# Two-layer hybrid encoder: probabilities of head pairs 0 to 5 turned in 32x32 blocks by VectorE and put in place through a DRAM scratch array

## Chip, core and metric

One core of one Trainium2 chip. The metric is the time on the device for one execution, in microseconds (us); lower is better. All data is float32. A product of two float32 matrices is made of three passes of TensorE: each operand is split into a high part (rounded to `fp32r`) and a low part (what is left), and high x high, high x low and low x high are summed.

## What is computed

```python
def hybrid_layer(x, w_in, ...):                 # two layers, SEQ 1024, D_MODEL 2048
    h = jnp.einsum('bsd,de->bse', x, w_in)
    a_v, a_gate, b_q, b_k, b_v, b_gate, c_q, c_k, c_v, c_gate = jnp.split(h, _split_points(), axis=-1)
    a_out = pool_mixer(a_v, a_group_w, a_scale) * jax.nn.silu(a_gate)
    b_out = swa_sink_attention(b_q, b_k, b_v, b_sinks) * jax.nn.silu(b_gate)
    c_out = chunk_relbias_attention(c_q, c_k, c_v, c_rel_bias) * jax.nn.silu(c_gate)
    y = jnp.einsum('bse,ed->bsd', jnp.concatenate([a_out, b_out, c_out], axis=-1), w_out)
    return _layer_norm(DEEPNORM_ALPHA * x + y, ln_gain, ln_bias)

# B: 16 heads of 64 on 2 key heads; a chunk of 64 queries sees its own chunk and the one before
s = jnp.einsum('bnqhgd,bnkhd->bnhgqk', qc, kb) * (B_HEAD_DIM ** -0.5)
p = jax.nn.softmax(jnp.concatenate([s, sink], axis=-1), axis=-1)[..., :-1]
o = jnp.einsum('bnhgqk,bnkhd->bnqhgd', p, vb)
```

## The kernel before

The work is four **steps** (`it`): two layers, each in two halves of 512 positions. A step has a part for the branches A and C (`pair`), the **B stage**, and the output projection. Everything is written by hand: each engine has its own program, and they meet at semaphores. An engine runs its program strictly in order, so an instruction that waits holds all that stand behind it.

**Weights.** The weights come in units of 128 rows x 512. For each unit SP loads `raw` (`load_unit`), ScalarE copies its high part `wh` (`split`), GpSimd subtracts to get the low part `wl`, and TensorE multiplies (`project`, 12 products of 512 columns). The ring has four slots. ScalarE's `slot(s)` splits unit s + 3 once TensorE has finished unit s - 1; SP loads unit s once GpSimd has finished with unit s - 4.

**B stage.** Eight pairs of heads ("tiles") go through in turn, two to a round (`two_tiles`), with 16 units of weights to a round: units 0 to 7 go with the even tile (g = 0, probabilities in `prob`), units 8 to 15 with the odd one (g = 1, in `odd_scores`). Rounds are three; tile 6 goes with the last eight units and tile 7 with the output projection. The 8 chunks of a tile are handled in two groups of four (`u` = 0, 1; "four 0" and "four 1"), each a 128 x 512 array. For one tile, in order:

- TensorE, `b_scores`: the scores of both fours after unit 0 (even) or 8 (odd), high and low parts side by side in PSUM.
- ScalarE, `b_low_part`: copies the low parts; VectorE, `b_max`: adds them, takes each row's negated maximum.
- ScalarE, `b_exp`: the exponentials and their sums; VectorE, `b_normalise`: divides.
- TensorE, `b_transpose`: turns the four 128x128 blocks of a four against `ident` into PSUM, after unit 4 and after half of unit 5.
- ScalarE, `b_hi` and VectorE, `b_lo`: the high and low part of the turned block, into `pt`, from PSUM.
- TensorE, `b_attend`: `pt` x `bv` after half of unit 7; a four needs its `b_lo`.
- ScalarE, `b_low_rows` and VectorE, `b_add`: fold the parts of the result into `att`; later `b_product` (times the gate), ScalarE's `mix_hi` and VectorE's `mix_lo` make a row of the mix.

Between these VectorE also rotates the queries of later tiles (`rotate`, `rotated_query`) and opens gates (`gate_ready`).

Of the kernel before, what the change touches and what calls it, by code (L numbers as in the profile page):

```python
# [36 lines left out]
P = 128  # L37
# [17 lines left out]
TWOS = B_TILES // 2  # L55
C_KEYS = 640
# [47 lines left out]
def build(nc, x, x_t, wall, a_gw, a_scale, sinks, rel_rev, ln_gain, ln_bias, rope_cos, rope_sin,  # L104
          pool_coef, pool_inv, out):
    with ExitStack() as ctx:
# [17 lines left out]
        rel_d = nc.dram_tensor("bias_row_scratch", (DEPTH * 8, TZ), F32, kind="Internal").ap()  # L124
        tz_d = nc.dram_tensor("bias_rows_scratch", (DEPTH * 8, P * TZ), F32, kind="Internal").ap()
# [196 lines left out]
        b_pv = sem("b_pv")  # L322
        b_low_ok = sem("b_low_ok")
# [69 lines left out]
        def _(sp):  # L393
            sp.sem_inc(res_out, 16)
            sp.sem_inc(turned_out, 16)

# [11 lines left out]
            def turned_values(it, p, part):  # L408

                sp.wait_ge(vt_ok, p + ((C_PAIRS + 1) * it + 1))  # L410
                for i in range(2 * part, 2 * part + 2):
                    for m in range(4):
                        sp.dma_start(vals[32 * m:32 * (m + 1), :].rearrange("a (d i b) -> a d i b", i=4, b=32)[:, :, i, :],  # L413
                                     tmp[32 * i:32 * (i + 1), :].rearrange("a (d m b) -> a d m b", m=4, b=32)[:, :, m, :]
                                     ).then_inc(vals_in, 16)

# [43 lines left out]
            for it in range(STEPS):  # L460
                with sp.Fori(0, C_PAIRS) as p:
                    for s in range(U_C):
# [12 lines left out]
                        if s == 10:  # L475

                            sp.wait_ge(bias_ok, p + (C_PAIRS * it + 1))
                            if it:
                                sp.wait_ge(rope_ok, (B_TILES + 1) * it)
                                sp.wait_ge(bt_full, 2 * B_TILES * it)  # L480
# [43 lines left out]
                with sp.Fori(0, TWOS - 1) as t:  # L524
                    for s, first in enumerate((8, 12, 20, 16)):
                        for q in range(4):
                            load_unit(it, t * (2 * U_B) + (B0 + U_B + 4 * s + q), q, t * (2 * U_B) + (B0 + first + q))
                for s in range(U_B):
                    load_unit(it, O0 - U_B + s, s % RING)
                if it + 1 == STEPS:  # L530
                    break
                with sp.Fori(0, 2) as m:
                    for s in range(2 * U_N):
                        load_unit(it, m * (2 * U_N) + (O0 + s), s % RING)
                        for gg in range(8):
# [4 lines left out]
                            sp.wait_ge(bt_full, 2 * B_TILES * (it + 1))  # L540
# [47 lines left out]
        def _(pe):  # L588
# [65 lines left out]
            def b_scores(it, v, g):  # L654
# [5 lines left out]
                pe.wait_ge(b_read, v * 2 + (2 * B_TILES * it + 1 + last_pair))  # L660
                for c in range(CHUNKS):
                    if c == 4:
                        pe.wait_ge(b_read, v * 2 + (2 * B_TILES * it + 2 + last_pair))
# [29 lines left out]
            for it in range(STEPS):  # L693
# [83 lines left out]
                def two_tiles(t, first):  # L777
# [7 lines left out]
                    b_scores(it, t * 2, 0)  # L785
                    for s in range(1, 4):
                        quarter(s)
# [3 lines left out]
                    quarter(4)  # L791
                    b_transpose(it, t * 2, 0, 0)
                    quarter(5, range(0, 2))
                    b_transpose(it, t * 2, 0, 1)
                    quarter(5, range(2, 4))
                    quarter(6)
                    quarter(7, range(0, 2))
                    b_attend(it, t * 2, 0)
                    quarter(7, range(2, 4))
                    pe.wait_ge(gate_ok, t * 2 + (MIXES * it + 2 * C_PAIRS + 2))  # L800
                    quarter(8)
                    b_scores(it, t * 2 + 1, 1)
                    for s in range(9, 12):
                        quarter(s)
                    pe.wait_ge(rope_raw, t * 2 + (ROTS * it + 4))
                    quarter(12)
                    b_transpose(it, t * 2 + 1, 1, 0)
                    quarter(13, range(0, 2))
                    b_transpose(it, t * 2 + 1, 1, 1)
                    quarter(13, range(2, 4))  # L810
                    quarter(14)
                    quarter(15, range(0, 2))
                    b_attend(it, t * 2 + 1, 1)
                    quarter(15, range(2, 4))
# [10 lines left out]
                b_scores(it, v, 0)  # L825
                for s in range(1, 4):
                    gate_unit(s)
# [3 lines left out]
                gate_unit(5, range(0, 2))  # L831
                b_transpose(it, v, 0, 1)
                gate_unit(5, range(2, 4))
# [96 lines left out]
        def _(act):  # L930
# [76 lines left out]
            def b_low_part(it, v, g):  # L1007
# [3 lines left out]
                else:  # L1011
                    act.wait_ge(bt_full, v * 2 + (2 * B_TILES * it - 2 * g))
                for u in range(2):
# [13 lines left out]
            def b_hi(it, v, g, fours=range(2)):  # L1027
                for u in fours:
                    act.wait_ge(bt_full, v * 2 + (2 * B_TILES * it + u + 1))
                    copy(b_pth[:, u, :, :], b_sc[g][:, u, :, :]).then_inc(bt_hi, 1)  # L1030

# [15 lines left out]
            for it in range(STEPS):  # L1047
# [110 lines left out]
                def two_tiles(t, first):  # L1158
# [4 lines left out]
                    if first:  # L1163
# [7 lines left out]
                        copy(v_cols[:, HD:HD + HALF], v_bank).then_inc(vt_ok, 1)  # L1171
                    slot(1)
                    b_low_part(it, t * 2, 0)
                    if first:
# [3 lines left out]
                        copy(bv[:, :, :, 0:HD], vn_bank).then_inc(vh_ok, 1)  # L1178
                    b_exp(it, t * 2, 0, 0)
                    slot(2)  # L1180
                    b_exp(it, t * 2, 0, 1)
                    slot(3)
                    if not first:
# [3 lines left out]
                    tanh_gate(0)  # L1187
                    slot(5)
                    b_hi(it, t * 2, 0)
                    if not first:  # L1190
                        mix_hi(t * 2 + (nb + 2 * C_PAIRS), t * 2 + (MIX_B - 1))
                    slot(6)
                    slot(7)
                    b_low_rows(it, t * 2, 0)
                    slot(8)
                    slot(9)
                    b_low_part(it, t * 2 + 1, 1)
                    b_query(it, t * 2 + 2, 0)
                    slot(10)
                    b_exp(it, t * 2 + 1, 1, 0)  # L1200
                    slot(11)
                    b_exp(it, t * 2 + 1, 1, 1)
                    slot(12)
                    slot(13)
                    b_hi(it, t * 2 + 1, 1)
                    b_query(it, t * 2 + 3, 1)
                    slot(14)
                    slot(15)
# [675 lines left out]
```

## Time and profile before

| | |
|---|---|
| Time, median of 3 runs | 2834.49 us (2831.67 to 2835.14) |
| Profiled execution, span | 2832.5 us |
| TensorE (PE) busy | 2814.1 us (99%) |
| TensorE weight loads (PEld) | 2357.2 us (83%) |
| VectorE (DVE) busy | 1769.6 us (62%) |
| ScalarE (ACT) busy | 1301.8 us (46%) |
| GpSimd (POOL) busy | 1273.5 us (45%) |
| DMA, mean | 133 GB/s |
| Granted TensorE clock | 9 tenths or more in all 40 slices |

The profiled execution is given by its span, first instruction to last, which lies 2.0 us under the median of the runs. "Busy" of TensorE overlaps from product to product: a product of 512 columns is shown as 0.39 us, while one starts every 0.23 us. Where a helper such as `lo` or `copy` records an instruction, all its uses carry the helper's line (L1339, L932), and the tile's name tells them apart.

### The profile page before, as it was taken

The numbers are of one execution on the slowest core, as the hardware profiler recorded it, in microseconds if no ns is written. First come the engines' busy times: TensorE is split into PE (matmuls) and PEld (weight loads), VectorE is DVE, ScalarE is ACT, GpSimd is POOL, SyncE is SP. The second block draws the span as 40 slices with busy tenths as digits, with TensorE's granted clock in tenths as the row PEclk, the third lists the DMA queues.
The fourth block names the chain that finished last, engine by engine and source line by source line (L and its number), as shares of the span: only waits on it lengthen the run. The fifth ranks groups of instructions, "written<-read, shape, count | busy, mean of one in ns | idle before, by whom it ended". The sixth has DMA issues, their size and how long they took to land.

```text
span 2832.5 us, 45484 instructions
## 1 busy us (share of the span) xinstructions
PE 2814.1 (99%) x13348; PEld 2357.2 (83%) x13348; DVE 1769.6 (62%) x2946; ACT 1301.8 (46%) x2695; POOL 1273.5 (45%) x926
## 2 busy tenths in 40 slices
PE   9999999999999999999999999999999999999998
PEld 7888888888888888888888888888888888888886
DVE  5555578723777777873266666896137766678625
ACT  4444456523444445653244444654235444456521
POOL 4444444444444434444454444444444444344441
PEclk9999999999999999999999999999999999999999
DMA  6444323355555533235565553334564444323442
GB/s 201 129 127 120 101 86 86 94 178 180 173 166 161 150 94 86 85 95 180 172 188 170 169 167 93 86 85 123 160 209 131 132 149 148 89 84 83 136 157 102
DMA packets 293620, 377.08 MB, mean 133 GB/s; under 512 B 123360, under 2 KB 131584, under 8 KB 289792
## 3 DMA queue, kind: packets, MB, share of 16 engines
q1 hardware_dynamic: 289712, 359.86, 42.8%
q10 hardware_dynamic: 3792, 15.73, 1.4%
q8 instruction: 66, 1.08, 0.2%
q14 instruction: 50, 0.41, 0.0%
HBM read 320.94 MB, written 53.50 MB: 132 GB/s over the span
## 4 chain that ended last, share of the span: by engine, by line
PE 97%; DVE 1%; issue 1%; SPq 0%; DMA 0%; ACTq 0%; POOL 0%; ACT 0%; POOLq 0%; DVEq 0%
PE acc L590 68%; PE sc L590 18%; PE pv L590 9%; PE sc L638 2%; PE sc L675 1%; SPq L413 0%; DMA first_x<-in_x_t 0%; DMA raw<-in_wall 0%; ACTq L1062 0%; PE sc L613 0%; DVE last_sums L1803 0%; POOL wl L1306 0%; DVE last_sums L1802 0%; SPq L456 0%; SPq L405 0%
## 5 line engine op out<-in xcount | busy, mean ns | idle before, releaser
L1306 POOL TENSOR_TENSOR wl<-raw,wh 128x512 fp32r<-128x512 f32 x920 | 1272.8, 1387 | 1515.3 <-ACT wh L932 1513.9
L932 ACT ACTIVATE wh<-raw 128x512 fp32r<-128x512 f32 x920 | 576.5, 631 | 1061.7 <-PE acc L590 720.2
L590 PE MATMUL acc<-xh,wh 128*128 128x512 f32 x2624 | 1034.8, 394 | 1.8 <-DVE xl L1339 1.8
L590 PE MATMUL acc<-xl,wh 128*128 128x512 f32 x2624 | 1023.6, 390 | 0.0
L590 PE MATMUL acc<-xh,wl 128*128 128x512 f32 x2624 | 1023.4, 390 | 0.0
L590 PEld LDWEIGHTS acc<-xh,wl 128*128 128x128 f32 x2624 | 493.1, 188 | 105.7
L590 PEld LDWEIGHTS acc<-xh,wh 128*128 128x128 f32 x2624 | 493.7, 188 | 98.2 <-DVE xl L1339 2.3
L590 PEld LDWEIGHTS acc<-xl,wh 128*128 128x128 f32 x2624 | 494.1, 188 | 94.7
L1339 DVE TENSOR_TENSOR xl<-prob,xh 128x512 f32 x48 | 55.8, 1163 | 233.6 <-ACT xh L932 233.6
L590 PE MATMUL sc<-wh,mixh 128*128 128x512 f32 x496 | 193.5, 390 | 0.1
L590 PE MATMUL sc<-wl,mixh 128*128 128x512 f32 x496 | 193.0, 389 | 0.0
L590 PE MATMUL sc<-wh,mixl 128*128 128x512 f32 x496 | 193.0, 389 | 0.0
L1339 DVE TENSOR_TENSOR pt<-sc,pt 128x512 fp32r<-128x512 f32 (+3 forms) x192 | 120.0, 663 | 83.6 <-ACT pt L932 82.6
L932 ACT ACTIVATE pt<-sc 128x512 fp32r<-128x512 f32 (+3 forms) x192 | 104.1, 577 | 82.1 <-PE sc L675 43.8
L984 ACT ACTIVATE prob<-sc,nmax 128x640 f32<-128x640 f32 (+4 forms) x128 | 84.8, 663 | 70.8 <-DVE nmax L1392 69.1
L590 PEld LDWEIGHTS sc<-wh,mixh 128*128 128x128 f32 x496 | 93.1, 188 | 19.5 <-POOL wl L1306 0.5
L590 PEld LDWEIGHTS sc<-wh,mixl 128*128 128x128 f32 x496 | 93.1, 188 | 19.5
L590 PEld LDWEIGHTS sc<-wl,mixh 128*128 128x128 f32 x496 | 93.1, 188 | 19.1
L590 PE MATMUL acc<-wh,mixh 128*128 128x512 f32 x256 | 100.0, 391 | 0.0
L590 PE MATMUL acc<-wh,mixl 128*128 128x512 f32 x256 | 99.7, 389 | 0.0
L590 PE MATMUL acc<-wl,mixh 128*128 128x512 f32 x256 | 99.7, 389 | 0.0
L590 PE MATMUL pv<-wh,mixh 128*128 128x512 f32 x240 | 93.4, 389 | 0.0
(220 smaller groups left out, 3598.5 us busy)
## 6 DMA issues: line engine op xcount, KB each, us to landing
raw<-in_wall SPq DMA_DIRECT2D x920, 256.0 KB, 2.7
res_scratch<-res ACTq DMA_DIRECT2D x12, 1024.0 KB, 4.0
res<-res_scratch SPq DMA_DIRECT2D x12, 1024.0 KB, 4.9
res<-in_x SPq DMA_DIRECT2D x8, 1024.0 KB, 7.4
x_scratch<-res SPq DMA_DIRECT2D x8, 1024.0 KB, 5.2
x_t_scratch<-turned SPq DMA_DIRECT2D x128, 64.0 KB, 2.5
prob<-x_t_scratch SPq DMA_DIRECT2D x32, 256.0 KB, 2.8
res<-x_scratch SPq DMA_DIRECT2D x8, 1024.0 KB, 6.0
```

What stands on the lines that cost most here:

```text
L590: return nc.tensor.matmul(o, lhsT, rhs, start=start, stop=stop)
L638: last = nc.tensor.transpose(sc[h][:, cs], prob[:, h, cs], ident[:])
L675: last = nc.tensor.transpose(b_sc[g][:, u, c, :], probs(v, g)[:, u, c, :], ident[:])
L932: return nc.scalar.activation(o, i, ACT.Copy, scale=scale)
L984: nc.scalar.activation(prob[:, h, c0:C_KEYS], sc[h][:, at:at + C_KEYS - c0], ACT.Exp, bias=nmax[:, h, 0:1], accum_out=psums[:, h, 0:1]).th ...
L1306: nc.gpsimd.tensor_tensor(wl[:, s, :], raw[:, s, :], wh[:, s, :].bitcast(F32), ALU.subtract).then_inc(w_lo, 1)
L1339: return V.tensor_tensor(o, whole, hi.bitcast(F32), ALU.subtract)
```

## The change

For tiles 0 to 5 of each step TensorE no longer turns the probabilities. VectorE turns each 32x32 block in place at the end of `b_normalise`; SP stores the four in four pieces to a scratch array in DRAM, so that the blocks change places, and loads it back into the same buffer; ScalarE and VectorE then take the high and low part from there. The attend of an even tile moves from half of unit 7 to half of unit 9, that of an odd tile from half of unit 15 to half of unit 1 of the next round. The two fours of the scores are computed in two places, after units 0 and 2 (8 and 10). Tiles 6 and 7 are still turned by TensorE.

```diff
+        prob_d = nc.dram_tensor("b_prob_scratch", (2, 4 * P, P), F32, kind="Internal").ap()
...
+            def store_prob(it, v, g, u):
+                sp.wait_ge(prob_in[u], v * 16 + (16 * TURNED * it + 16))
+                sp.wait_ge(bs_prob, v * 2 + (2 * B_TILES * it + u + 1))
+                for r in range(4):
+                    sp.dma_start(prob_d[u].rearrange("(j b) q -> b j q", b=32)[:, :, 32 * r:32 * (r + 1)],
+                                 (b_prob, odd_prob)[g][32 * r:32 * (r + 1), u, :, :].rearrange("b c (m a) -> b (c m) a", a=32)
+                                 ).then_inc(prob_out[u], 16)
+            def load_prob(it, v, g, u):
+                sp.wait_ge(prob_out[u], v * 64 + (64 * TURNED * it + 64))
+                sp.dma_start((b_prob, odd_prob)[g][:, u, :, :], prob_d[u].rearrange("(c k) q -> k c q", k=P)
+                             ).then_inc(prob_in[u], 16)
+            def turned_prob(it, v, g, s):
+                if s == 3:
+                    store_prob(it, v, g, 0)
+                if s == 5:
+                    load_prob(it, v, g, 0)
+                    store_prob(it, v, g, 1)
+                if s == 7:
+                    load_prob(it, v, g, 1)
...
+                            if 4 * s + q < 8 and not first_two:
+                                turned_prob(it, t * 2 - 1, 1, 4 * s + q)
+                            if 4 * s + q >= 8:
+                                turned_prob(it, t * 2, 0, 4 * s + q - 8)
                             load_unit(it, t * (2 * U_B) + (B0 + U_B + 4 * s + q), q, ...)
...
+            def b_turned_hi(it, v, g, fours=range(2)):
+                for u in fours:
+                    act.wait_ge(prob_in[u], v * 16 + (16 * TURNED * it + 32))
+                    if not (isinstance(v, int) and v + it == 0):
+                        act.wait_ge(b_pv, v * 2 + 2 * B_TILES * it)
+                    copy(b_pth[:, u, :, :], probs(v, g)[:, u, :, :]).then_inc(bt_hi, 1)
...
-                    V.tensor_tensor(probs(v, g)[:, u, :, :], probs(v, g)[:, u, :, :], r, ALU.mult).then_inc(bs_prob, 1)
+                    last = V.tensor_tensor(probs(v, g)[:, u, :, :], probs(v, g)[:, u, :, :], r, ALU.mult)
+                    if turn:
+                        V_(last)
+                        both = probs(v, g)[:, u, :, :].rearrange("p c k -> p (c k)")
+                        last = V.transpose(both, both)
+                    last.then_inc(bs_prob, 1)
...
-                    lo(b_ptl[:, u, :, :], b_sc[g][:, u, :, :], b_pth[:, u, :, :]).then_inc(bt_lo, 1)
+                    lo(b_ptl[:, u, :, :], (probs(v, g) if turned else b_sc[g])[:, u, :, :], b_pth[:, u, :, :]).then_inc(bt_lo, 1)
```

SP, first round of a step: its DMAs from the weights of the first round on; `wall` holds the weights. First before, then after.

```order
L521 DMA brope<-in_rope_sin 128x512
L405 DMA raw<-in_wall 128x512 [waits w_lo] x8
L524 UNCONDITIONAL_BRANCH
L524 ISA
L405 ISA [waits w_lo]
L405 DMA raw<-in_wall 128x512
```

```order
L411 DMA raw<-in_wall 128x512 [waits w_lo] x19
L428 DMA b_prob_scratch<-prob 32x16x32 [waits bs_prob,prob_in0]
L428 DMA b_prob_scratch<-prob 32x16x32 x3
L411 DMA raw<-in_wall 128x512 [waits w_lo] x2
L435 DMA prob<-b_prob_scratch 128x4x128 [waits prob_out0]
L428 DMA b_prob_scratch<-prob 32x16x32 [waits bs_prob,prob_in1]
L428 DMA b_prob_scratch<-prob 32x16x32 x3
L411 DMA raw<-in_wall 128x512 [waits w_lo] x2
L435 DMA prob<-b_prob_scratch 128x4x128 [waits prob_out1]
L411 DMA raw<-in_wall 128x512 [waits w_lo] x4
```

Before, nothing but weight loads stood here. Now the stores and loads of the even tile stand between the loads of units 11 to 15: four 0 is stored ahead of unit 11 (the nineteenth load behind the eight of the first queries is unit 10), its load back and the store of four 1 are ahead of unit 13, the second load back ahead of unit 15.

ScalarE, first round of a step, from the exponential of four 1 of the even tile on (`wh<-raw` is the split of a weight unit). First before, then after.

```order
L1022 ACTIVATE prob,psums<-prob,nmax 128x128 x4
L932 ACTIVATE wh<-raw 128x512 [waits w_used,w_raw2]
L932 ACTIVATE wh<-raw 128x512 [waits w_used,w_raw3]
L956 ACTIVATE gate0<-acc0 128x512 [waits w_used]
L932 ACTIVATE wh<-raw 128x512 [waits w_used,w_raw0]
L932 ACTIVATE pt<-sc0 128x4x128 [waits bt_full] x2
L932 ACTIVATE wh<-raw 128x512 [waits w_used,w_raw1]
L932 ACTIVATE wh<-raw 128x512 [waits w_used,w_raw2]
L932 ACTIVATE av<-pv 64x512 [waits b_fold,b_pv]
```

```order
L1059 ACTIVATE prob,psums<-prob,nmax 128x128 x4
L969 ACTIVATE wh<-raw 128x512 [waits w_used,w_raw0]
L969 ACTIVATE wh<-raw 128x512 [waits w_used,w_raw1]
L969 ACTIVATE pt<-prob 128x4x128 [waits prob_in0]
L969 ACTIVATE wh<-raw 128x512 [waits w_used,w_raw2]
L969 ACTIVATE wh<-raw 128x512 [waits w_used,w_raw3]
L969 ACTIVATE pt<-prob 128x4x128 [waits prob_in1]
L969 ACTIVATE wh<-raw 128x512 [waits w_used,w_raw0]
L969 ACTIVATE odd_scores_55<-sc1 128x512 [waits bs_full,bt_lo]
L969 ACTIVATE av<-pv 64x512 [waits b_fold,b_pv]
```

The exponential of four 1 has moved behind the tanh of `gate0`, and each copy into `pt` now waits for a DMA (`prob_in0`, `prob_in1`) with splits of weight units directly behind it.

VectorE, first round, from the normalising of four 1 of the even tile to its second `b_lo`, after the change.

```order
L1488 TENSOR_TENSOR prob<-prob,rinv 128x512 [waits dve_step]
L1492 STREAM_TRANSPOSE prob<-prob 128x512 [waits dve_step]
L1393 TENSOR_TENSOR pt<-prob,pt 128x4x128 [waits bt_hi]
L1539 SCALAR_TENSOR_TENSOR s1<-acc1,brope 128x512 [waits bq_ok,w_used]
L1540 STREAM_SHUFFLE s0<-acc1 128x512
L1542 SCALAR_TENSOR_TENSOR s0<-s0,brope 128x512 [waits rope_raw]
L1543 TENSOR_TENSOR s0<-s0,s1 128x512 [waits dve_step]
L1393 TENSOR_TENSOR pt<-prob,pt 128x4x128 [waits bt_hi]
L1474 TENSOR_TENSOR odd_scores_55<-sc1,odd_scores_55 128x512 [waits b_part]
```

The turn is new, and the two `b_lo` (`pt<-prob,pt`) read SBUF alone and stand on either side of a rotation; the first maximum of the odd tile is behind them.

## Rows read from the trace of the kernel before

**Rows 1.** The page, part 1: busy time of each engine.

```profile
PE 2814.1 (99%) x13348; PEld 2357.2 (83%) x13348; DVE 1769.6 (62%) x2946; ACT 1301.8 (46%) x2695; POOL 1273.5 (45%) x926
```

**Rows 2.** Waits: total us, times, longest.

```profile
PEld sc L590 <- DVE pt L1339: 0.3, 2, 0.2
```

**Rows 3.** TensorE in order of time: start us, us, operation.

```profile
441.12 0.60 PE L675 MATMUL sc<-ident,odd_scores 128*128 128x128 f32 x4
441.47 0.48 PE L590 MATMUL acc<-xh,wh 128*128 128x512 f32 x1
441.79 0.39 PE L590 MATMUL acc<-xl,wh 128*128 128x512 f32 x1
442.02 0.40 PE L590 MATMUL acc<-xh,wl 128*128 128x512 f32 x1
...
465.78 0.60 PE L675 MATMUL sc<-ident,prob 128*128 128x128 f32 x4
```

**Rows 4.** One round: span, busy PE, PEld, DVE, ACT, POOL, clock, DMA.

```profile
426.10:475.40 49.30, 49.30 (x241) 41.40 (x240) 43.97 (x71) 30.24 (x76) 22.61 (x16) 1.00 0.31 86
```

**Rows 5.** Groups by shape: busy us, mean ns, idle before.

```profile
L1306 POOL TENSOR_TENSOR wl<-raw,wh 128x512 fp32r<-128x512 f32 x920 | 1272.8, 1387 | 1515.3 <-ACT wh L932 1513.9
...
L1339 DVE TENSOR_TENSOR xl<-prob,xh 128x512 f32 x48 | 55.8, 1163 | 233.6 <-ACT xh L932 233.6
...
L1339 DVE TENSOR_TENSOR pt<-sc,pt 128x512 fp32r<-128x512 f32 x80 | 52.1, 683 | 28.9 <-ACT pt L932 28.7
```

**Rows 6.** Two tiles' VectorE instructions: shortest, median, longest ns.

```profile
L1431 DVE TENSOR_TENSOR mx<-psums,esink x64: 154/1144/1260, 361.2 to 2657.4; 128x4 f32<-128x4 f32 x64
...
L1510 DVE STREAM_TRANSPOSE turned<-res x32: 668/671/715, 742.0 to 1677.4; 128x512 f32<-128x512 f32 x32
```

**Rows 7.** The page, part 6: KB each, median us to landing.

```profile
x_t_scratch<-turned SPq DMA_DIRECT2D x128, 64.0 KB, 2.5
prob<-x_t_scratch SPq DMA_DIRECT2D x32, 256.0 KB, 2.8
```

**Rows 8.** SP in order of time, four stores behind each other.

```profile
755.59 1.99 SPq L436 DMA_DIRECT2D x_t_scratch<-turned  x4
```

**Rows 9.** ScalarE in order of time, an odd tile and an exponential.

```profile
441.31 0.63 ACT L932 ACTIVATE wh<-raw 128x512 fp32r<-128x512 f32 x1 [2.09 <-PE acc L590]
...
443.57 0.60 ACT L932 ACTIVATE pt<-sc 128x512 fp32r<-128x512 f32 x1 [1.14 <-PE sc L675]
...
458.35 0.30 ACT L1020 ACTIVATE esink<-nmax,sink 128x4 f32<-128x4 f32 x1 [2.62 <-DVE nmax L1425]
...
460.10 0.62 ACT L932 ACTIVATE wh<-raw 128x512 fp32r<-128x512 f32 x1
```

**Rows 10.** GpSimd in order of time.

```profile
442.02 1.29 POOL L1306 TENSOR_TENSOR wl<-raw,wh 128x512 fp32r<-128x512 f32 x1 [1.43 <-ACT wh L932]
```

**Rows 11.** VectorE in order of time, first rows of its pieces.

```profile
444.06 0.69 DVE L1480 SCALAR_TENSOR_TENSOR s<-acc,brope 128x512 f32<-128x512 f32 x1
...
446.78 1.28 DVE L1339 TENSOR_TENSOR pt<-sc,pt 128x512 fp32r<-128x512 f32 x2
...
448.20 0.69 DVE L1339 TENSOR_TENSOR bq<-s,bq 64x512 fp32r<-64x512 f32 x1
...
450.84 1.38 DVE L1446 TENSOR_TENSOR av<-pv,av 64x512 f32<-64x512 f32 x2
452.26 0.85 DVE L1454 TENSOR_TENSOR att<-av 64x256 f32<-64x256 f32 x2
...
456.45 0.69 DVE L1420 TENSOR_TENSOR prob<-sc,prob 128x512 f32<-128x512 f32 x1
...
458.22 0.68 DVE L1420 TENSOR_TENSOR prob<-pv,prob 128x512 f32<-128x512 f32 x1
...
461.00 1.25 DVE L1431 TENSOR_TENSOR mx<-psums,esink 128x4 f32<-128x4 f32 x1
...
462.50 0.69 DVE L1434 TENSOR_TENSOR prob<-prob,rinv 128x512 f32<-128x512 f32 x1
```

## What I predicted

> **What bounds the kernel now.** I read the page's busy line first: TensorE is busy 99% of the span, VectorE 62% [rows 1]. So TensorE's time is the kernel's time, unless something makes it wait. The list of waits says that nothing does in the B stage: its wait for the split probabilities (`pt`) is 0.3 us in all [rows 2]. Then TensorE's order of time: a plain product of 512 columns starts 0.23 us after the one before. A group of four probability turns starts at 441.12, the product behind it at 441.47, the next at 441.79, the third at 442.02: 0.90 us where two plain spacings are 0.45, so **a group costs 0.45 us**. From the group at 441.12 (first of an odd tile) to that at 465.78 (first of the next even tile) half a round of two tiles takes 24.66 us, with two groups in it [rows 3]. Last the windows: over a whole round VectorE, 62% on average, is busy 43.97 of 49.30 us [rows 4]. The average hides that this engine is nearly full exactly where work is added to it.
>
> **What is removed.** 2 groups x 6 tiles x 4 steps = 48 groups x 0.45 = 21.6 us of TensorE. The scores now stand in two places of a tile, 28 more breaks; a break costs between nothing and the 0.1 us that the turns' group loses behind it (0.32 in place of 0.23 [rows 3]), so 0 to 2.8 us, taken as 1.3. Net 20.3 us, 5.1 a step. Half a round without a wait would be 24.66 - 0.90 + 0.05 = 23.8 us. This is all the change can give.
>
> **What is added off TensorE.** For each four blocks one VectorE turn of 128x512, 0.67 us: the same operation on `res` takes 0.668 to 0.715 over 32 of them [rows 6]. The low part (`b_lo`) now reads `prob` in SBUF beside `pt`, where it read PSUM. Such a subtraction with PSUM takes 0.68 on average, one with two SBUF inputs 1.16 (`xl<-prob,xh`) [rows 5], so 0 to 0.5 us more. The reason is seen in the 128x4 addition, shortest 0.154 us, median 1.144: it stands still while GpSimd makes a `wl` (1.39 us, 16 a round) [rows 5, 6]. I call that a hold, 1.0 us. Then four stores and a load on SP. The nearest rows are the stores of turned tiles, 64 KB each in the same pieces of 32 numbers: four are issued in 1.99 us, so 0.4 to 0.5 each, and one lands 2.5 us after its issue; a 256 KB load lands after 2.8 [rows 7, 8], taken although its runs are longer (512 numbers against 128). I keep 0.4 us to either side of each landing for the bounds.
>
> The Trainium skill (DMA: Bandwidth & Descriptors, Anatomy of one DMA) gives a DMA 2.0 us and its bytes over 436 GB/s, fitted to another issuing path; an estimate by it is 2.6 us for the load, and the sum below would be about 8 us less. The Trainium skill (VectorE: DVE Perf Modes, The three transpose paths and the rules behind it) sends a 128x128 turn to TensorE wherever PSUM will do, which speaks against the change; it prices a 128x128 in 32x32 blocks at 311 ns in bf16, an estimate of 1.24 us for four against the 0.67 in the row, and by it the sum would be some 18 us more.
>
> **Where the path goes now.** Before, TensorE turned the blocks itself and attended two units later. Now from the end of a tile's second exponential (E for an even tile, F for an odd one) to its second attend (e, o) everything goes through SP, whose stores and loads are tied to the weight loads between them, each of which waits for GpSimd's `wl` four units back, which waits for ScalarE. I add up four hops of this loop.
>
> *E to e.* ScalarE's next `wh` 0.63, GpSimd 1.39, SP issues the raw load of unit 12 (0.4) and the load of four 0, it lands 2.8; ScalarE, which stood at that wait, copies `pt` 0.60 and only then splits unit 10 (0.63), GpSimd 1.39, raw load 0.4, load of four 1 lands 2.8, copy 0.60, `b_lo` 0.68: 12.3, and nine hand-overs of 0.08 (ScalarE's `wh` ends 441.94, GpSimd starts 442.02) [rows 5, 7, 9, 10]. **13.0 us.** The store of four 1 (VectorE done about E + 2, landed about E + 7) hides behind this.
>
> *e to F.* The copy of the new low part 0.4 after e, `b_max` 1.7, `b_add` twice 2.3 (1.38 + 0.85 and gaps), normalise 1.2 (2.19 as shown, with a hold of 1.0), the turn 0.7, `b_max` 1.6, exponential 1.75 (458.35 to 460.10) [rows 6, 9, 11]: 11.95, and one hold. **12.9.**
>
> *F to o.* VectorE's two operations of `rotated_query` (0.7 each) began with the exponential and end 0.4 before F, `rotate` 2.7, normalise 1.2, turn 0.7, one hold: the block is ready at F + 5.2. Four stores, the last issued 1.6 later, landed 2.5 after that: 9.3. Load 2.8, copy 0.60, `b_lo` 0.68 [rows 5 to 9, 11] and three hand-overs: **13.6.**
>
> *o to E.* As e to F, with `b_product` and `mix_lo` (0.7 each) between: 13.4, and one to two holds: **14.9.**
>
> What has to be met is 23.8 us from attend to attend. o to e is 14.9 + 13.0 = 27.9, so TensorE waits 4.1; e to o is 12.9 + 13.6 = 26.5, so it waits 2.7. A round then takes 54.4, longer than the 49.3 of now. Per step: the first tile has no attend before it (wait 0.3), three odd ones 8.1, two more even ones 8.2, and tile 6, still turned by TensorE, gets its second block late by 1.8 (it is needed 13.7 us after the attend of tile 5: the rest of unit 1, units 2 to 5, one four of scores, one group). 18.4 waited, 5.1 saved, 13.3 lost; four steps, **+53 us**. The profiled execution's span is 2832.5, 2.0 under the median of the runs; on the median, 2834.5 + 53 = 2888.
>
> The rest costs nothing: ScalarE's copies keep their number. The weights' halves have this cover: unit 8, the tightest, is made by E + 2.1 (0.63 and 1.39), and TensorE, which leaves o and asks for unit 8 after 18.7 us of its own work, is there at E + 3.8. Were ScalarE later by 1.7 us there, each further one would be lost twice a round.
>
> **Rivals.**
> 1. *All hidden.* The tile has 47.5 us a round and every hop shrinks into it: 2834.5 - 20 = 2814. Against it: without one hold and with landings of 2.4 the hops are 11.9, 11.95, 12.2 and 13.3, 49.4 in all. Chance 0.08.
> 2. *Holds are rare and DMAs quick* (those hops): waits of 1.4 and 0.4 a time, 4.0 a step, 1.1 under what is saved: 2834.5 - 4.5 = 2830. VectorE as a plain bound without the chain says about the same: 43.97 + 4 x 0.67 + 4 x 0.48 = 48.6 a round against 47.5. It decides at a round of 49.3. Chance 0.15, on both sides of the 0.2%.
> 3. *SP's queue starves the weights.* Four times 2 us of issue and 2,048 more small pieces a group, TensorE waiting for `wl` and not for `pt`. For it: SP is in order and a store waits for VectorE with a weight load behind. Against: ScalarE needs a raw unit four units after the one before it in its slot, 4 x 24.66 / 8 = 12.3 us, of which split, `wl`, issue and landing take 0.63 + 1.39 + 0.4 + 2.8, so 7 us are over. If each of the 48 groups added 1.5 us to the above: 2960. Chance 0.07.
> 4. *The forecast*, 0.70. Its own range is hops of 0.5 us less or 1 more each: waits change by 1 down or 2 up, five and a half times a step: 2866 to 2932.
>
> Range 2822 to 2925: from between rivals 1 and 2 to the forecast's upper end. A measurement of this kernel can tell about 0.2% (5.7 us). Faster 0.17 (rival 1, and half of 2), same 0.06, slower 0.77.
>
> **What would show it.** In the changed profile: `DVE pt` as releaser of TensorE, some 18 us a step, at the attends alone and not at `wl`; rounds of about 54 us in the windows; ScalarE waiting for the loads of `prob` and `odd_scores`; the turn at 0.67; loads landing near 2.8 us; VectorE waiting for `pt` copies. It would be wrong if attends start without a wait (the store and load land sooner, or holds are rarer), or if TensorE waits for `wl` first.

## The result and the profile after

The changed kernel takes **2900.1 us**, median of 4 runs (2898.9 to 2904.2), against 2834.3 for the kernel before (2831.7 to 2835.1): a ratio of **1.0239, 95% interval 1.0228 to 1.0251**. It is 65.8 us slower; the forecast was 53.5 slower, 2888. The profiled execution has a span of 2897.1 us.

First the page's line of busy times:

```profile
PE 2817.7 (97%) x13156; PEld 2351.2 (81%) x13156; DVE 1780.5 (61%) x2994; ACT 1300.3 (45%) x2695; POOL 1276.8 (44%) x926
```

Against [rows 1] 192 matmuls are gone and the busy time of TensorE is no smaller. The list of waits (total us, times, longest) says where it now stands; before there was one such line, of 0.3 us [rows 2]:

```profile
ACT pt L969 <- DMA prob<-b_prob_scratch: 91.9, 24, 4.6
PEld sc L630 <- DVE pt L1393: 59.3, 26, 5.4
ACT pt L969 <- DMA odd_scores<-b_prob_scratch: 56.7, 24, 5.0
PE sc L630 <- DVE pt L1393: 54.1, 24, 5.2
...
PE sc L714 <- DVE prob L1488: 4.8, 4, 1.2
...
PE acc L630 <- POOL wl L1360: 0.2, 1, 0.2
```

The lines of PE and PEld are the same 24 attends seen from the engine's two queues, and are not added. TensorE waits for `pt`, ScalarE for the two loads, and TensorE waits for a weight (`wl`) but once, 0.2 us. The 59.3 us at the attends are 14.8 a step; with the 1.2 of tile 6 (`prob`) that is 16, where the forecast had 18.4. But a step grew by 16.9 us (see the hops below) although 5.1 were saved, so 22 are lost. The other 6 a step are about what TensorE lost by a lower clock: its granted clock is 0.990 on average, 0.998 before, and 0.8% of the span is 23 us. Now one round, from the second attend of an even tile to the next, in windows (us, then busy PE, PEld, DVE, ACT, POOL, granted clock, DMA share, GB/s):

```profile
377.58:432.32 54.74, 51.02 (x224) 42.00 (x224) 45.63 (x75) 30.23 (x77) 22.17 (x17) 0.94 0.46 116
```

It lasts 54.74 us against 49.30 [rows 4]; the eight such rounds of the kernel last 54.7 to 57.0, mean 55.9. Forecast: 54.4. The clock in the round shown is 0.94. The new operations, from the transfers (KB each, median us to landing) and from the tile's rows (shortest, median, longest ns):

```profile
b_prob_scratch<-prob SPq DMA_DIRECT2D x96, 64.0 KB, 2.6
prob<-b_prob_scratch SPq DMA_DIRECT2D x24, 256.0 KB, 3.1
b_prob_scratch<-odd_scores SPq DMA_DIRECT2D x96, 64.0 KB, 1.9
odd_scores<-b_prob_scratch SPq DMA_DIRECT2D x24, 256.0 KB, 3.2
```

```profile
L1492 DVE STREAM_TRANSPOSE prob<-prob x24: 711/712/718, 357.9 to 2646.3; 128x512 f32<-128x512 f32 x24
```

The loads take 3.1 and 3.2 us where [rows 7] gave 2.8, the turn 0.71 where [rows 6] gave 0.67. Last, one odd attend, TensorE in order of time:

```profile
401.40 0.74 PE L630 MATMUL pv<-pt,bv 128*128 128x256 f32 x4 [0.32 <-DVE pt L1393]
404.64 1.22 PE L630 MATMUL sc<-pt,bv 128*128 128x256 f32 x4 [2.51 <-DVE pt L1393]
405.66 0.63 PE L630 MATMUL acc<-xh,wh 128*128 128x512 f32 x1
406.09 0.63 PE L630 MATMUL acc<-xl,wh 128*128 128x512 f32 x1
```

The first half of the attend (`pv`) goes nearly at once, the second (`sc`, four 1) waits 2.51 us. Behind it the products start 0.43 us apart and not 0.23, which the section on the hardware comes back to.

**The hops.** With E and F the end of a tile's second exponential and e and o its second attend, as in the prediction, the eight full rounds give, as means: E to e 13.5 (13.0 forecast), e to F 13.4 (12.9), F to o 13.8 (13.6), o to E 15.2 (14.9): 55.9 against 54.4. From a step's first scores to those of tile 7 it took 175.5 us in each step before, and takes 190.6, 191.9, 194.4 and 192.6 now: +16.9 a step on average, where +13.3 was forecast.

### The profile page after: what moved, and what is told of

Its sections match the earlier page's. It is cut to its first block and busy times, and to the rows that moved or that the text cites. A ratio compares the mean times of both kernels' runs of the same rounds, so it can differ in the third digit from the quotient of the medians.

```text
span 2897.1 us, 45012 instructions
## 1 busy us (share of the span) xinstructions
PE 2817.7 (97%) x13156; PEld 2351.2 (81%) x13156; DVE 1780.5 (61%) x2994; ACT 1300.3 (45%) x2695; POOL 1276.8 (44%) x926
## 2 busy tenths in 40 slices
DMA packets 420342, 402.27 MB, mean 139 GB/s; under 512 B 225504, under 2 KB 258304, under 8 KB 416512
## 5 line engine op out<-in xcount | busy, mean ns | idle before, releaser
L1393 DVE TENSOR_TENSOR pt<-sc,pt 128x640 fp32r<-128x640 f32 (+4 forms) x144 | 88.8, 656 | 69.2 <-ACT pt L969 68.2
L969 ACT ACTIVATE pt<-sc 128x640 fp32r<-128x640 f32 (+4 forms) x144 | 75.7, 572 | 51.1 <-PE sc L678 38.3
```

The source lines that it names most:

```text
L969: return nc.scalar.activation(o, i, ACT.Copy, scale=scale)
L1393: return V.tensor_tensor(o, whole, hi.bitcast(F32), ALU.subtract)
```

## Experiments

All were run beside the kernel before (medians 2833.4 to 2834.2). The ratio is to that kernel's time in the same session, with its 95% interval. Those without the transfers, the turn or the pieces of the store do not put the blocks in their places.

### 1. No stores and loads

```diff
             def turned_prob(it, v, g, s):
-                if s == 3:
-                    store_prob(it, v, g, 0)
...
+                pass
...
-                    act.wait_ge(prob_in[u], v * 16 + (16 * TURNED * it + 32))
+                    act.wait_ge(bs_prob, v * 2 + (2 * B_TILES * it + u + 1))
```

> The changed kernel without the stores to the scratch array and the loads back; ScalarE waits for the end of VectorE's turn instead. It leaves out that the blocks change places, so the probabilities stay turned block by block. Theory, the loop through SP and the DMAs: from the end of a second exponential to the second attend 13.6 us (even) and 13.8 us (odd) become about 4.6 and 6.3, attend to attend needs 19.8 and 19.7 of the 23.8 us that TensorE's own work takes, no attend waits, and the time is that of before less what was taken from TensorE: about 2814 us. Rival, VectorE full by its sheer work: it still has 48.6 us to do in a round of 47.5, so TensorE waits about 1 us a round and a half in each step: about 2825 us, rounds of 48.6. Rival, the scores in fours and the later attends cost by themselves: 2835 or more.

2843.0 us (2840.2 to 2844.4), ratio 1.0031 [1.002, 1.0043]. One round of it in windows, and its wait at the attends:

```profile
452.02:501.81 49.79, 47.99 (x224) 39.88 (x224) 47.34 (x76) 30.08 (x77) 23.16 (x16) 1.00 0.28 84
```

```profile
PE sc L624 <- DVE pt L1387: 20.4, 21, 1.8
```

The transfers cost 57 us, the greater part of the loss. But without them the kernel is still not faster, and my expectation (2814, no attend waits) was wrong. This round is 49.8 us (the eight have a mean of 50.1), of which VectorE is busy 47.3, and it waits for only 0.6; the rest are the small gaps between its instructions. The hops did not fall to the 4.6 and 6.3 us that I had named: E to e is 10.0 and F to o 12.1, because VectorE has other work in its program between the turn and the second `b_lo`. So with the turn VectorE alone, in its order, needs more than the 47.5 us that TensorE would. That is the plain bound of rival 2 of the prediction (48.6 against 47.5), with less busy time than I had counted and gaps of 1.9 us a round that I had not. The time alone would also fit the last rival above (the new order costs by itself, 2835 or more); experiment 2 tells them apart by the attends, which do not wait there.

### 2. The new order alone, and neither transfers nor turn

The first kernel lets TensorE turn the blocks again, after units 6 and 7 (14 and 15), in the changed order of scores and attends; turn, stores and loads are out (of the diff only the even tile is shown). The second is experiment 1 and has a one-column copy in place of the turn.

```diff
-                    for s in range(4, 8):
-                        quarter(s)
+                    for s in range(4, 7):
+                        quarter(s)
+                    b_transpose(it, t * 2, 0, 0)
+                    quarter(7)
+                    b_transpose(it, t * 2, 0, 1)
...
```

```diff
-                        last = V.transpose(both, both)
+                        last = V.tensor_copy(sq2[:, 0:1], rinv[:, n, 0:1])
```

> The changed kernel's order (scores in fours, attends 1.5 to 2 units later), but TensorE turns the probabilities as before, after units 6 and 7 (even) and 14 and 15 (odd); no turn on VectorE, no scratch array. Theory, turn and transfer are what costs: VectorE has its old work, attends start without a wait, and the time is that of before plus up to 3 us for the breaks: 2834 to 2838 us. Rival, the new order costs by itself: attends wait for VectorE here too, 2850 us or more.

> The changed kernel without the DMAs of the scratch array and without VectorE's turn. It leaves out the turning altogether. Theory, without the DMAs VectorE's row of work is the loop (49.8 us a round measured): four turns of 0.7 less bring it to 47.0, under TensorE's 47.5, and only the first attends wait a little: 2814 to 2820 us. Rival, the waits left without the DMAs come from the order in which VectorE and ScalarE take turns, not from the amount: 2835 us or more.

2841.7 us (2839.3 to 2845.2), ratio 1.0029 [1.002, 1.0039], and 2823.4 (2822.6 to 2824.2), ratio 0.9961 [0.9947, 0.9975]. Both are some 5 us above the middle of what I expected, and the same wait says why. It is tile 6, which TensorE still turns, in the new order; with the order alone none of the 24 attends of tiles 0 to 5 waits. The rows are of the order alone, then of the kernel without turn and transfers:

```profile
PE sc L708 <- DVE prob L1488: 5.1, 4, 1.3
```

```profile
PE sc L708 <- DVE prob L1482: 5.0, 4, 1.3
```

A step takes 177.15 us with the order alone, 1.7 more than before. 1.3 is this wait, so all breaks of a step together cost 0.2 to 0.4: counted from start to start, a lone four of scores loses about 0.02 us to the products behind it. Without turn and transfers a step is 172.57: 2.9 less than before, and 5.4 of turns saved less 1.3 of tile 6, 1.1 at the attends (4.2 us in all) and the breaks is 2.6 to 2.8. So TensorE's saving was priced rightly; and in this order, even with turn and transfers free, 10 us (0.4%) is all there is to gain.

### 3. The turn and the store, one at a time

```diff
-                for r in range(4):
-                    sp.dma_start(prob_d[u].rearrange("(j b) q -> b j q", b=32)[:, :, 32 * r:32 * (r + 1)],
-                                 (b_prob, odd_prob)[g][32 * r:32 * (r + 1), u, :, :].rearrange(...)
-                                 ).then_inc(prob_out[u], 16)
+                sp.dma_start(prob_d[u].rearrange("(c k) q -> k c q", k=P), (b_prob, odd_prob)[g][:, u, :, :]
+                             ).then_inc(prob_out[u], 16)
...
```

> The changed kernel with VectorE's 128x512 turn (0.7 us) replaced by a copy of one column; stores and loads stay. It leaves out the turn inside the blocks. Theory, the loop: of the hops from attend to attend the one from an even to an odd attend loses two turns (1.4 us), the one from an odd to an even attend one (0.7 us; its second turn is hidden behind the load of the first four), so 3 x 1.4 + 2 x 0.7 = 5.6 us a step, 22 us in all: about 2878 us. Rival, VectorE full by its work: four turns a round and none hidden, 2.8 us a round, 6.5 us a step, and the waits for the loads vanish with them: about 2874 us or less. Rival, the DMAs alone set the time: no change, 2900 us.

> The changed kernel with the four stores of runs of 32 numbers replaced by one store of the same 256 KB in runs of 128 numbers. It leaves out that the blocks change places. Theory, the loop: the store of the second four is landed about 2.8 us after its start and not 4.1; this is on the path only in the odd tile (in the even one the load of the second four waits for a weight load that is later than the store), so 1.4 us x 3 x 4 = 17 us: about 2883 us. Rival, the small pieces crowd the DMA engines and slow the weight loads and the loads back everywhere: both kinds of hop fall by 2 us or more, 2850 us or less. Rival, stores are hidden: 2900 us.

Without the turn (the one-column copy of above): 2890.1 us, ratio 1.0202 [1.0185, 1.0219], 10 less than the change, half of what I expected. Its hops are 13.5, 13.0, 13.8 and 14.2: taking the turn out gives 0.4 us in e to F and 1.0 in o to E, and nothing in F to o, where the expectation had counted it. There the load of four 1 still goes out at F + 8.8, for F + 9.0 with the turn. With one store in place of four: 2902.1, ratio 1.0242 [1.0225, 1.0259], no difference, where I had expected 2883. SP in order of time in its first odd tile:

```profile
398.36 0.38 SPq L427 DMA_DIRECT2D b_prob_scratch<-odd_scores  x1
400.18 2.05 SPq L411 DMA_DIRECT2D raw<-in_wall  x2
402.27 0.43 SPq L433 DMA_DIRECT2D odd_scores<-b_prob_scratch  x1
```

The store costs 0.38 us of SP and not 2, and the load back goes out no sooner: the two weight loads ahead of it are issued at 400.18 and end at 402.23, and the load follows at 402.27. The forecast's path for F to o, where the landed store is what the load waits for, is not the only one. In the changed kernel's first odd tile, with F at 390.95, it is the same:

```profile
396.05 1.95 SPq L428 DMA_DIRECT2D b_prob_scratch<-odd_scores  x4
398.04 1.89 SPq L411 DMA_DIRECT2D raw<-in_wall  x2
399.97 0.43 SPq L435 DMA_DIRECT2D odd_scores<-b_prob_scratch  x1
```

The last store is issued at 397.5 and lands 1.9 us later, at 399.4; the weight loads hold SP until 399.93, 0.5 us longer.

### 4. The load of four 1 earlier, and the normalising first

The first kernel moves the load back of four 1 ahead of one weight load more (s == 6 in place of 7). The second has also the normalising of the odd tile's four 1 ahead of the rotation. The third has also the load of four 0 at s == 4.

```diff
-                if s == 7:
+                if s == 6:
                     load_prob(it, v, g, 1)
```

```diff
                     rotated_query(i + (ROTS * it + 4), 0)
-                    rotate(it, i + 4, i * U_B + (B0 + U_B + 11), 0)
                     b_normalise(it, i + 1, 1, (1,), True)
+                    rotate(it, i + 4, i * U_B + (B0 + U_B + 11), 0)
```

> The changed kernel with the load back of the second four one place earlier in SP's program, ahead of the next weight load. Same work, same result. Theory, the loop through SP's order: in the even tile the load no longer waits for the split and the low part of unit 10 and starts about 1 us earlier (when the store has landed), in the odd tile the store sets its start and nothing changes: 1 us x 2 x 4 = 8 us, about 2892 us. Rival, VectorE full by its work: no change, 2900 us. Rival, a weight load held back by the wait for the store costs more than that: slower than 2900 us.

> The changed kernel with the second load back one place earlier, as in the run before, and VectorE's normalising and turning of the odd tile's second four put ahead of the rotation of a later query. Same work, same result. Theory, the loop: the block is ready some 3 us earlier after the end of the odd tile's second exponential; the hop from there to the attend, 13.2 us with the early load, falls to about 11.2 (then the weight load ahead sets the load's start), 2 x 3 x 4 = 24 us under the 2882 of that run: about 2858 us. Rival, VectorE's total work sets the pace already: the rotation it put off comes later all the same, 2875 to 2885 us.

> As the kernel with the normalising ahead of the rotation and the second load early, and the first load back one place earlier too, ahead of the weight load that it stood behind. Same work, same result. Theory: ScalarE's stand at the first load goes, the even hop (end of the second exponential to the second attend) falls from 11.9 to VectorE's own 10.3, the odd one to about 11; the rounds near the 49.8 that VectorE needs without any DMA: about 2850 us. Rival: a weight load held back by the wait for the first store starves ScalarE: slower than the kernel it is made from.

2882.4 us (1.0166 [1.0149, 1.0183]), 2888.5 (1.0188 [1.0171, 1.0205]) and 2883.5 (1.0177 [1.016, 1.0194]). The first gives more than I expected: E to e falls from 13.5 to 11.8, because a weight load and the splits behind it are out of the way, and F to o falls from 13.8 to 13.2, where I had expected no change: with one weight load fewer ahead of it the load goes out as the last store lands, at F + 8.5 for F + 9.0. The second should have shortened F to o by 2 us (2858 us in all) and lengthened it, from 13.2 to 13.7. Its first odd tile shows how; F is at 392.5. SP, then ScalarE, then GpSimd:

```profile
395.88 2.36 SPq L428 DMA_DIRECT2D b_prob_scratch<-odd_scores  x4
401.12 0.35 SPq L411 DMA_DIRECT2D raw<-in_wall  x1
401.51 0.43 SPq L435 DMA_DIRECT2D odd_scores<-b_prob_scratch  x1
```

```profile
397.24 0.63 ACT L969 ACTIVATE bq<-s 64x512 fp32r<-64x512 f32 x1 [4.09 <-DVE s L1543]
397.88 0.63 ACT L969 ACTIVATE mixl<-s 64x512 fp32r<-64x512 f32 x1
398.53 0.63 ACT L969 ACTIVATE wh<-raw 128x512 fp32r<-128x512 f32 x1
```

```profile
399.25 4.78 POOL L1360 TENSOR_TENSOR wl<-raw,wh 128x512 fp32r<-128x512 f32 x3 [4.32 <-ACT wh L969]
```

The stores end at 398.2, but SP stands until 401.1 at one weight load: its slot is free when GpSimd has made a `wl`, GpSimd waits 4.32 us for ScalarE's split, and ScalarE stands 4.09 us at the copy of the rotated query, which VectorE now makes last. The wait was moved from the stores to the weights. The third kernel has the same wait: it should have come to 2850, but F to o is 13.7 and not 11, and E to e 11.3 and not 10.3.

### 5. Both chains cut

This is the third kernel of experiment 4, but in the odd tile the load back is issued right behind the stores, ahead of that weight load; then the same with the rotation first again.

```diff
                 if s == 5:
                     store_prob(it, v, g, 1)
-                if s == 6:
+                    if g == 1:
+                        load_prob(it, v, g, 1)
+                if s == 6 and g == 0:
                     load_prob(it, v, g, 1)
```

> As the run with both fours early, with one difference: in the odd tile SP issues the load back of four 1 right behind its four stores, ahead of the weight load of unit 6. Theory (weights tie): in the runs with the normalising first, SP issued these stores from 395.9 to 398.2 and the load only at 401.5, because one weight load stood between; that load waited until 401.1 for GpSimd's wl, GpSimd for ScalarE's split at 398.5, and ScalarE stood from 393.1 to 397.2 at the query copies that wait for VectorE's rotation. So putting the rotation off only moved the wait to the weights. With the weight load behind, the load back goes out when the stores have landed, at about 399.5 to 400.3, and the odd hop F to o falls from 13.7 to 12.2 to 12.8: 12 such hops, 2883 - 11 to 18 = 2865 to 2872. Rival (VectorE's own work in order sets the odd hop, as it sets the even ones without any DMA): F to o stays at 13.6 to 13.7 and the time at 2883 within 3. A third way: the weight load now goes out later and TensorE waits for wl; the time rises above 2886 and wl shows up as a releaser.

> The run with the odd tile's load in front, but with VectorE's order of the change put back: the rotation stands ahead of the normalising of the odd tile's second four again. In the changed kernel the odd hop has two chains of the same length: rotation, normalise, turn, stores, landed (stores issued 396.05 to 398.00, landed about 400), and rotation, query copies, split, two wl, weight load (399.9). Theory (both chains hold, so both must go): with only the weight load out of the way the load back waits for the stores and is issued at about F + 9, as in the changed kernel; F to o stays at 13.2 to 13.7 and the time comes to 2876 to 2884. Rival (the weight load alone was the limit, and the place of the rotation is nothing): F to o 12.1 as in the run before, 2857 within 4.

2857.3 us (2854.7 to 2860.4), ratio 1.0083 [1.0066, 1.0099], and 2874.0 (2873.0 to 2874.8), ratio 1.0142 [1.0125, 1.0159]. SP in the first odd tile, of the normalising first and of the rotation first:

```profile
395.47 2.09 SPq L428 DMA_DIRECT2D b_prob_scratch<-odd_scores  x4
399.36 0.38 SPq L435 DMA_DIRECT2D odd_scores<-b_prob_scratch  x1
401.20 4.96 SPq L411 DMA_DIRECT2D raw<-in_wall  x4
```

```profile
397.90 1.94 SPq L428 DMA_DIRECT2D b_prob_scratch<-odd_scores  x4
401.27 0.38 SPq L435 DMA_DIRECT2D odd_scores<-b_prob_scratch  x1
401.70 1.45 SPq L411 DMA_DIRECT2D raw<-in_wall  x3
```

Now the load follows the last store's issue by 1.8 and 1.4 us, as the stores land. F to o is 12.1 in all but one of the twelve tiles of the first, and 12.7 to 13.0 in ten of the twelve of the second. 12.1 is also what it takes in experiment 1, without any transfer: there VectorE's own order is the limit again. The exception takes 13.5. TensorE comes to that attend late, with no wait left, after the stretch behind the even attend at half clock (the last three figures are granted clock, DMA share and GB/s):

```profile
483.60:487.60 4.00, 4.00 (x11) 3.33 (x12) 3.53 (x8) 3.90 (x12) 1.09 (x1) 0.50 0.27 66
```

The second came 2 us under its expectation (2876 to 2884), since the stores landed sooner than I had counted. Side by side (the load of four 0 stands at s == 4 but where noted; that alone was worth 5 us, 2888.5 against 2883.5):

| | rotation first | normalising first |
|---|---|---|
| weight load ahead of the load back | 2882.4 (four 0 at s == 5) | 2883.5 |
| load back ahead | 2874.0 | **2857.3** |

The weight load alone is worth 3 to 8 us, the place of the rotation alone nothing or a loss, both together 20 to 25: two chains of nearly equal length, and the longer one decides. My expectation for the first (2865 to 2872) was too high: beside F to o, which gave 1.6 us, o to E fell too, from 15.6 to 14.9 or 15.4. What these 0.2 to 0.7 us come from is not settled; it is 15.4 in the three rounds in which TensorE came to the odd attend with less than 0.1 us to wait, and 14.9 in the five in which it waited 0.9. The 14 us that are left above experiment 1 lie in E to e (11.2 for 10.0) and e to F (13.4 for 12.8), and no kernel with the turn and the transfers came below the one before.

## Why the prediction was nearly right, point by point

- **What bounds the kernel, and what is removed: right.** Turns 5.4 us a step, breaks 0.2 to 0.4 of it (0.3 taken): experiment 2.
- **Rival 1, all hidden (2814): wrong, and it could not have come.** VectorE's own work makes 49.8 us a round (experiment 1), and even without turn and transfers it was 2823 (experiment 2).
- **The loop through SP: right, its size too small by 1.5 us a round.** The forecast of 2888 was 12 us short. TensorE waits for `pt` at the attends alone, ScalarE 148.6 us for the two loads, rounds of 55.9 for 54.4. Two rounds a step are 3.1 of the 3.6 us that a step is longer than forecast.
- **E to e, forecast 13.0, measured 13.5.** Two terms were sized too small. The load took 3.1 for 2.8, twice in the hop. And in seven of the eight full rounds the first `wl` took 1.7 for 1.39; in the eighth it took 1.3, and that hop is 13.0 although its loads took 3.1 and 3.0, so other terms, about 0.5 in all, were too large. The Trainium skill (DMA: Bandwidth & Descriptors, Anatomy of one DMA), by which I had estimated 2.6, is further off; the measurement decides.
- **e to F, forecast 12.9, measured 13.4.** VectorE in its order of time in the first round shows the term:

```profile
383.31 2.42 DVE L1513 TENSOR_TENSOR att<-fold_mid 64x256 f32<-64x256 f32 x2
```

  Its neighbour `att<-av` is 0.85 us in [rows 11], so my sum had 1.85 with one hold, and in the kernel before this pair took 1.6 to 1.9. Here GpSimd makes two `wl` one after the other beside it (382.72 to 385.45), and the pair takes 2.4 to 2.6 in six of the eight full rounds, 0.6 to 0.8 more than the sum had. In the other two it takes 1.4 and 1.6, but the 128x4 addition behind it 1.14, about the same hold in two parts.
- **F to o, forecast 13.6, measured 13.8: the step incomplete, the near number partly luck.** "Four stores, the last issued 1.6 later, landed 2.5 after that: 9.3" names one chain. The stores had landed at F + 8.5, after 1.9 us each and not 2.5. What let the load go at F + 9.0 were the two weight loads ahead of it. One term that was too large hid the chain that was missing; taking out the turn or three of the four stores gave nothing here (experiment 3), and experiments 4 and 5 show that both chains hold. I had followed the weights for E to e and for TensorE, and not here, where ScalarE's query copies stand between the rotation and the splits.
- **o to E, forecast 14.9, measured 15.2.** This mean hides two values: 14.7 in the three rounds with the granted clock at 0.50 behind the odd attend, 15.5 to 15.6 in the other five. Why the hop is shorter there is open.
- **The turn: size right, place not.** Forecast 0.67, measured 0.71. It was in three of the four hops of the sum (not in E to e), and taken out it gave 10 us and not the 22 of experiment 3: in F to o it lay beside the weight loads, and e to F gave 0.4 of 0.7. The Trainium skill (VectorE: DVE Perf Modes, The three transpose paths and the rules behind it), by which four blocks would be an estimate of 1.24 us, is dearer than this trace; its rule that TensorE turns 128x128 blocks while PSUM will do is the right choice here, for the loop behind the turn more than for the turn.
- **Tile 6, forecast 1.8, measured 1.2; the first tile, forecast 0.3, measured 0.3 to 0.8.** Near.
- **What TensorE loses: 22 us a step for 18.4, and not in one form.** All was to be waits. Some 16 were, and some 6 went by at the lower clock, of which the prediction says nothing; since the hops set the time, this mostly shortened the next wait.
- **The range.** "The forecast's upper end" is 2932 in one line and 2925 in the next; the measured time lies inside either.
- **Rival 3, weights starved: TensorE waited once, 0.2 us.** That SP and the weights cost nothing beyond holds for TensorE's `wl`; it is not so for the loop, where a weight load in front of a load back is worth up to 26 us (experiment 5).
- **Rival 2's plain bound** was the nearest account of what is left when the transfers are gone. Its size was wrong: by it a step changes by 2 x 1.1 - 5.1 us, a gain of 2.9, and measured were 9.5 us more for the four. It left out VectorE's gaps, 1.9 us a round (49.8 less 47.3 busy and 0.6 waited), and tile 6.

## To carry to other kernels

A step moved off the bounding engine is paid where its result must come back: count the loop from the last instruction on which the moved work depends to the wait that it feeds, and compare it with the time of the bounding engine for the same tile, before counting what is saved. Where a transfer's issue shares an in-order queue with other waits, follow each of these waits back too: shortening one chain (here the rotation put off) can lengthen the other, and only the two cuts together show what either is worth. And take the busy time of the helper with its gaps: VectorE at 44 of 49.3 us had no room in this order for 2.7 us more.

## What the runs showed of the hardware

**The granted clock after a wait.** Windows of the changed kernel: two of 4 us behind the odd attend at 404.64, which had waited 2.5 us, then the wait of another odd attend, 2.6 us without a product, and the 4 us behind it:

```profile
404.64:408.64 4.00, 4.00 (x11) 3.33 (x12) 3.53 (x8) 3.90 (x12) 1.10 (x1) 0.50 0.18 66
408.64:412.64 4.00, 4.00 (x17) 3.27 (x16) 3.78 (x7) 1.35 (x6) 1.28 (x1) 0.74 0.11 30
1188.00:1190.58 2.58, 0.00 (x0) 0.00 (x0) 0.69 (x1) 1.41 (x3) 0.18 (x1) 1.00 0.54 155
1190.58:1194.58 4.00, 4.00 (x20) 3.40 (x21) 3.61 (x7) 3.90 (x12) 1.11 (x1) 1.00 0.26 66
```

At 404.64 TensorE had done only the four small products of `pv` in some 3 us, and the clock was at half (1.2 GHz) for the next 4 us and more: 11 matmuls fall into these 4 us, where behind 1190.58 there are 20. At 1190.58, after a wait as long, it stayed at 2.4 GHz; why the two differ is open. In the fastest version of experiment 5 it stayed at full behind odd attends that had waited 0.9 us, and behind its eight even attends that had waited 1.7 to 2.7 us it fell to 0.50 to 0.59 in four and stayed at full in four. In the changed kernel it mostly cost nothing, since TensorE then waits less at the next attend: in the full rounds 0.9 to 1.5 us at the even attend where the clock was 0.50 behind the odd one, 3.6 to 3.7 where it was 0.7, 5.2 where it was full. In the fastest version of experiment 5 it cost 1.4 us once, where no wait was left. It also fits that TensorE's busy time did not fall with 192 matmuls gone: 21.6 us of turns less, and 23 us at the mean clock.

**Transfers.** 64 KB in pieces of 32 numbers landed 1.9 to 2.6 us after issue and four of them took SP 2 us; 256 KB as one store took SP 0.4 us and landed after 2.4 to 3.4. The load back of 256 KB in runs of 128 numbers took 3.1 to 3.2 in the changed kernel, those of 512 numbers 2.8 [rows 7]. That the shorter runs cost the 0.3 to 0.4 us is not shown: the same loads back took 2.8 to 2.9 in the two kernels of experiment 5.
